# Gated merge of three chunks laid between the attention units of the next chunk, merge weights through a ring, pooling by chunk, rope tables built on the chip

### What is the reference?

```python
mod_x = jax.nn.silu(c) @ mod_w[l] + mod_b[l]
sh1, sc1, g1, sh2, sc2, g2 = jnp.split(mod_x[:, None, :], N_MOD, axis=-1)
...
h = modulate(rms_norm(x, norm1_g[l]), sh1, sc1)
proj = h @ w_in[l]
q = apply_axial_rope(rms_norm(heads(proj[..., :Q_W], N_HEADS), q_norm_g[l]), cos, sin)
k = apply_axial_rope(rms_norm(heads(proj[..., Q_W:Q_W + KV_W], N_KV_HEADS), k_norm_g[l]), cos, sin)
v = heads(proj[..., Q_W + KV_W:REST_START], N_KV_HEADS)
attn = window_attention(q, k, v, kc, vc, sink[l])
# merge_branches
a = attn @ w_attn_proj
p = multiscale_pool(pool_in, pool_w, pool_scale) @ w_pool_proj
ga, gp = jnp.split(jax.nn.sigmoid(gate_logits + gate_b), N_BRANCHES, axis=-1)
mix = (ga * a + gp * p) @ w_out
x_next = x + g1 * mix
# SwiGLU sub-layer
h = modulate(rms_norm(x_next, g), sh2, sc2)
a, b = jnp.split(h @ w_up, 2, axis=-1)
out = x_next + g2 * ((jax.nn.silu(a) * b) @ w_down)
```

### What was edited?

- Attention starts after the keys of chunk 0 and of the context and half of chunk 0's queries; the norms, keys and values of chunks 4, 1, 2 and 3 move between the first eight units, whose order is 1, 2, 0, 3.
- Merge groups of chunks 0, 1 and 2 stand in units 8 to 31, one each, beside the queries of chunks 2 and 3 and the pooling of chunks 1 to 3; chunk 3's first group is in step 32, and seven stand alone.
- The merge weights of chunks 0 and 1 and of two groups each of chunks 2 and 3 pass through a ring of eight 512 KB loads, refilled after each use; the other six stay resident.
- Pooling is done by chunk, with the 16 halo columns projected for every chunk and group.
- The rope tables are products of a row and a column factor, built on VectorE or GpSimd by chunk, instead of 2.4 MB of loads.
- 24 dot products stand beside the seven last merge groups, four to each of six; eight stand beside units 24 to 31.
- The scheduler knows activation tables (`tab`), and the priority bias of attention steps is 0 instead of 400.

```diff
-ABIAS = 400
+ABIAS = 0
+TABPEN = 90
...
+        def swap(g, e):
+            x = self.groups[g][0].tab
+            return e == "act" and x is not None and x != table[0]
...
+                    g = min(now, key=lambda x: pr[x] + (TABPEN if swap(x, e) else 0))
...
+    ropr = ropf[:, 0:72].rearrange("p (c r) -> p c r", c=2)
+    ropc = ropf[:, 72:200].rearrange("p (c r) -> p c r", c=2)
+
+    ropeT = [None] * 5
+    RO = [129.75, 133.75, 129.75, 133.75, 165.75]
+
+    def make_rope(ci):
+        n = CH[ci][1]
+        ropeT[ci] = T.tile(kb(RO[ci]), [128, 2, n], F32, "rope%d" % ci)
+        for cs in range(2):
+            for (r0, nr, o) in (((ci * 8, 8, 0),) if ci < 4 else ((32, 2, 0), (34, 2, 128))):
+                tt_any(ropeT[ci][:, cs, o:o + 64 * nr].rearrange("p (r c) -> p r c", c=64),
+                       ropr[:, cs, r0:r0 + nr].unsqueeze(2).to_broadcast([128, nr, 64]),
+                       ropc[:, cs:cs + 1, :].to_broadcast([128, nr, 64]), ALU.mult,
+                       [("ropf",)], [("rope%d" % ci, cs, o)], 0.2 + nr * 0.15, 0.12 + nr * 0.072, 2.0)
...
+        def mm(self):
+            n = self.n
+            ssb = self.ssb if self.ssb is not None else fbank()
+            self.ssb = ssb
+            for k in range(8):
+                q = nrm["sq"][k]
+                T.op("pe", lambda e, k=k, q=q: e.matmul(ps[ssb][:, :n], lhsT=ones[:], rhs=q[:, :n], start=(k == 0), stop=(k == 7)),
+                     reads=[("ones",), (nrm["q"] % k,)], writes=[PS(ssb)], inc=(k == 7), cost=n / 2330)
...
+    def norm_front(nn):
+        for k in range(8):
+            nn.sq(k)
+        nn.mm()
+        nn.root()
+
+    def norm_back(nn, r):
+        for k in r:
+            nn.hat(k)
+            nn.mod(k)
...
-    units = kv4(0) + [lambda: k_unit(4, 0), lambda: v_unit(4, 0), lambda: k_unit(4, 1)] + \
-        [(lambda ti=ti: q_unit(0, ti)) for ti in range(4)] + kv4(1) + [lambda: kc_unit(0), lambda: vc_unit(), lambda: kc_unit(1)] + \
-        [(lambda ti=ti: q_unit(0, ti)) for ti in range(4, 8)] + kv4(2)
...
+    for u in kv4(0):
         u()
-        for f in plan.get(i, ()):
-            f()
-        if i == 12:
-            xst["d"] = T.tile(kb(183.75), [128, 8, 512], F32, "xstd")
-            load_x(3, "d")
-            load_rope(3)
-            dma("pool", wpl[:], kview(wpld), ("wpl",), "wpl")
+    norm_front(nctx)
+    norm_back(nctx, range(8))
+    kc_unit(0)
+    vc_unit()
+    kc_unit(1)
+    for ti in range(4):
+        q_unit(0, ti)
...
+    def halo(cc):
+        for side in range(2):
+            if side == 0:
+                src, k0 = (hT[4][:, :, 120:128], "hT4") if cc == 0 else (hT[cc - 1][:, :, 504:512], "hT%d" % (cc - 1))
+            else:
+                src, k0 = (hT[4][:, :, 128:136], "hT4") if cc == 3 else (hT[cc + 1][:, :, 0:8], "hT%d" % (cc + 1))
...
+        b2 = fbank()
         for j in range(8):
-            T.op("pe", lambda e, j=j: e.matmul(ps[b][:, 0:16], lhsT=wpl[:, j, gi * 128:(gi + 1) * 128], rhs=hT[4][:, j, 120:136],
+            T.op("pe", lambda e, j=j: e.matmul(ps[b2][:, 0:16], lhsT=wpl[:, j, gi * 128:(gi + 1) * 128], rhs=hal[:, cc, j, :],
                                                start=(j == 0), stop=(j == 7)),
-                 reads=[("wpl",), ("hT4", j)], writes=[PS(b)], inc=(j == 7), cost=0.05)
-        T.op("dve", lambda e: e.tensor_scalar(out=u[:, 0:8], in0=ps[b][:, 0:8], scalar1=pedg[:, 0:1], scalar2=None, op0=ALU.mult),
-             reads=[PS(b), ("fcon",)], writes=[(uk, "l")])
-        T.op("dve", lambda e: e.tensor_scalar(out=u[:, LU - 8:LU], in0=ps[b][:, 8:16], scalar1=pedg[:, 1:2], scalar2=None, op0=ALU.mult),
-             reads=[PS(b), ("fcon",)], writes=[(uk, "r")])
-
-    def pl_chain(gi, cc):
+                 reads=[("wpl",), ("hal", cc, 0), ("hal", cc, 1)], writes=[PS(b2)], inc=(j == 7), cost=0.05)
...
-    c1w = [None] * 8
-    CWO = [159.75, 183.75, 199.8125, 113.75, 119.75, 125.75, 131.75, 137.75]
+
+    PART = (1, 0, 2)
+    rseq = [(cc, j, p) for cc in range(2) for j in range(8) for p in PART] + [(2, j, p) for j in range(2) for p in PART] + \
+           [(3, j, p) for j in range(2) for p in PART]
+    ring = {}
+    rnext = [0]
+
+    def ring_load():
+        if rnext[0] >= len(rseq):
+            return
+        r = rnext[0]
+        rnext[0] += 1
+        cc, j, p = rseq[r]
+        t = T.tile(kb(157.75 + 2 * ((r + 4) % 8)), [128, 8, 128], BF16, "rg%d" % r)
+        dma("pool", t[:].rearrange("p k n -> p (k n)"), c1wd[j, p], ("rg%d" % r,), "rg%d" % (r % 8))
+        ring[(cc, j, p)] = (t, "rg%d" % r)
+
+    cwr = [None] * 8
 
     def c1_load(j):
-        c1w[j] = T.tile(kb(CWO[j]), [128, 3, 8, 128], BF16, "cw%d" % j)
-        dma("pool", c1w[j][:].rearrange("p a k n -> p a (k n)"), kview(c1wd[j]), ("cw%d" % j,), "cw%d" % j)
+        cwr[j] = T.tile(kb(113.75 + 6 * (j - 2)), [128, 3, 8, 128], BF16, "cw%d" % j)
+        dma("pool", cwr[j][:].rearrange("p a k n -> p a (k n)"), kview(c1wd[j]), ("cw%d" % j,), "cw%d" % j)
+
+    def c1_weight(cc, j, p):
+        if (cc, j, p) in ring:
+            t, k = ring[(cc, j, p)]
+            return (lambda k: t[:, k, :]), (k,), ring_load
+        return (lambda k: cwr[j][:, p, k, :]), ("cw%d" % j,), (lambda: None)
...
+            w, wk, nxt = c1_weight(cc, j, 1)
+            mm(b1, w, hr, hk, [wk], 8)
+            nxt()
...
-    fill[0] = [[Q(1, 0)] + sqmm((0, 1)), sqmm((2, 3)), [qk_tail] + sqmm((4, 5)), sqmm((6, 7)) + [n3.root]]
...
-    fill[4] = [[Q(1, 4)], [PP(0, 0)], [qk_tail], [PP(0, 1)]]
-    fill[5] = [[Q(1, 5)], [PP(0, 2)], [qk_tail], [PP(0, 3)] + PC(0)]
...
-    fill[15] = [[Q(3, 5)], [Q(3, 6)], [qk_tail, Q(3, 7)], [qk_tail] + [(lambda g=g, h=h: pl_comp(g, h)) for g in range(4) for h in range(2)]]
-
-    units = [(n, jj) for n in range(16) for jj in range(2)]
...
+    fill[0] = [F(nh)] + B(nh) + KVH[:2] + [F(n1)] + B(n1) + KV1
+    fill[1] = [KVH[2], Q(0, 4), lambda: (load_x(2, "a"), load_d()), Q(0, 5), Q(0, 6), Q(0, 7)]
+    fill[2] = [F(n2)] + B(n2) + [R(2), wps_load, comp_load] + QS[1][0:2] + KV2[:2]
+    fill[3] = KV2[2:] + QS[1][2:4] + [f3] + B3
+    fill[4] = QS[1][4:8] + [qk_tail, two, R(3)] + [lambda: [halo(c) for c in range(4)]]
+    fill[5] = CP + KV3
+    fill[6] = [qk_tail, PP(0, 0), PP(1, 0), rings]
+    fill[7] = [PP(2, 0), PP(3, 0)]
+    for j in range(8):
+        fill[8 + j] = [QS[2][j]] + ([PP(j, 1)] if j < 4 else []) + [qk_tail]
+        fill[16 + j] = [QS[3][j], PP(j % 4, 2 + j // 4), qk_tail]
+        fill[24 + j] = []
+    fill[32] = []
+
+    units = [(1, 0), (2, 0), (0, 0), (3, 0), (1, 1), (2, 1), (0, 1), (3, 1)] + [(n, jj) for n in range(4, 16) for jj in range(2)]
+    JO = [2, 3, 4, 5, 6, 7, 0, 1]
...
-        if ui == 16:
-            for j in range(1, 8):
...
+        if ui == 24:
+            for j in range(2, 8):
...
-        if ui < 16:
-            f = [seq(*x) for x in fill[ui]]
-        else:
-            f = c1_groups(ui % 8, (ui - 16) // 8, fbank)
-        for i, seg in enumerate(((s[0],), (f[0],), (s[1], p0), (f[1],), (s[2], p1), (f[2],), (s[3],), (f[3],), (ptail, s[4]))):
+        n = len(fill[ui])
+        f = [list(fill[ui][n * i // 4:n * (i + 1) // 4]) for i in range(4)]
+        if ui >= 8:
+            for i, g in enumerate(c1_groups(ui % 8 if ui < 32 else JO[0], (ui - 8) // 8, fbank)):
+                f[i].insert(0, g)
+        for i, seg in enumerate(((s[0],), f[0], (s[1], p0), f[1], (s[2], p1), f[2], (s[3], ptail), f[3], (s[4],))):
             T.bias = -ABIAS if i % 2 == 0 else 0
             for g in seg:
                 g()
         T.bias = 0
-        if 16 <= ui < 32:
-            dot(ui - 16)
-            if ui % 8 == 7:
-                dot_fin(ui // 8 - 2)
+        if 24 <= ui < 32:
+            dot(ui - 24)
...
-    JO = [3, 4, 5, 6, 7, 0, 1, 2]
-    for i in range(1, 16):
-        cc, j = (2, i) if i < 8 else (3, JO[i - 8])
-        for g in c1_groups(j, cc, allb):
+    for i in range(1, 8):
+        for g in c1_groups(JO[i], 3, allb):
             g()
         if i == 1:
             load_xacc(0)
-            dot(16)
-        if i == 10:
             load_xacc(1)
-        if i == 12:
+            dot_fin(0)
+        if i == 5:
             load_xacc(2)
-        dot(16 + i)
+            load_xacc(3)
+        for d in range(4 + 4 * i, 8 + 4 * i) if i < 7 else ():
+            dot(d)
+    dot_fin(1)
```

More of the change, by code:

```diff
@@ L27 @@
 KB = 1024
-ABIAS = 400
+ABIAS = 0
+TABPEN = 90
 class Op:
-    __slots__ = ("idx", "eng", "fn", "dma", "inc", "cost", "deps", "alts", "nbytes", "grp", "ev", "waits")
+    __slots__ = ("idx", "eng", "fn", "dma", "inc", "cost", "deps", "alts", "nbytes", "grp", "ev", "waits", "tab")
     def __init__(self, idx, eng, fn, dma, inc, cost, alts, nbytes):
@@ L39, in __init__ @@
         self.waits = []
+        self.tab = None
 class Trk:
@@ L154, in engines, with late @@
             return tuple(o.alts) if o.alts else (o.eng,)
+        table = [None]
+        def swap(g, e):
+            x = self.groups[g][0].tab
```

(121 more changed lines are left out.)

197 lines of the change are left out of this document (83 added, 114 removed).

### What did one profiled run look like?

One profiled execution on the slowest core, in us unless ns is written; L12 is line 12 of the kernel. 1 busy time (PEld: TensorE's weight loads), 2 busy tenths in 40 slices (PEclk: granted clock), 3 DMA queues, 4 the chain that ended last, 5 costly groups with the idle time before them and its releaser, 6 DMA issues.

```text
span 1112.2 us, 14502 instructions; the slowest of 8 cores (1103.9 to 1112.2 us)
## 1 busy us (share of the span) xinstructions
PE 994.6 (89%) x5966; PEld 463.8 (42%) x5966; DVE 585.5 (53%) x1005; ACT 401.4 (36%) x574; POOL 196.7 (18%) x168
## 2 busy tenths in 40 slices
PE   1336887999786999999999999999999999999998
PEld 0113434444343444544444344444444444444443
DVE  4439878788986698733335782123431124411144
ACT  2236777778787456522223341110001110011100
POOL 3015532156620122000002451000000000000000
PEclk8568998999998999999999999999999999999999
DMA  9995000002249456170138206322042221022034
GB/s 246 272 279 130 20 1 1 11 1 39 33 67 183 144 173 179 58 152 1 48 105 164 44 1 91 52 38 38 1 64 41 39 38 19 1 38 38 1 133 170
DMA packets 31970, 87.77 MB, mean 79 GB/s; under 512 B 2080, under 2 KB 7200, under 8 KB 29600
## 3 DMA queue, kind: packets, MB, share of 16 engines
q0 software_dynamic: 17920, 31.16, 18.6%
q1 hardware_dynamic: 13984, 55.68, 15.2%
HBM read 109.61 MB, written 8.39 MB: 106 GB/s over the span
## 4 chain that ended last, share of the span: by engine, by line
PE 72%; DVE 14%; DMA 6%; SPq 4%; ACT 2%; issue 1%; POOL 0%; DVEq 0%; POOLq 0%; ACTq 0%
PE psall L1060 25%; PE psall L816 16%; PE psall L1074 14%; PE psall L542 5%; SPq L343 4%; DMA xsth<-xT 3%; PE psall L999 3%; DMA cw<-w_c 2%; PE psall L687 2%; PE psall L657 2%; DVE h2T L1028 2%; PE psall L724 2%; DVE pT L665 1%; DVE ta L552 1%; PE psall L582 1%; DVE hT L431 1%
## 5 line engine op out<-in xcount | busy, mean ns | idle before, releaser
L1060 PE MATMUL psall<-h2T,wu 128*128 128x512 bf16 x1408 | 304.9, 379 | 1.0 <-DVE actT L1064 0.5
L1060 PEld LDWEIGHTS psall<-h2T,wu 128*128 128x128 bf16 x1408 | 137.6, 98 | 167.6 <-DVE actT L1064 1.0
L1064 DVE TENSOR_TENSOR actT<-psall,sil 128x512 bf16<-128x512 f32 x88 | 60.8, 691 | 233.4 <-PE psall L1060 233.2
L1063 ACT ACTIVATE sil<-psall 128x512 f32<-128x512 f32 x88 | 52.6, 597 | 349.3 <-PE psall L1060 342.4
L660 ACT ACTIVATE pT<-psall 128x1024 bf16<-128x1024 f32 x160 | 155.7, 1025 | 27.6 <-PE psall L687 14.5
L1074 PE MATMUL psall<-actT,wd 128*128 128x512 bf16 x704 | 152.4, 379 | 0.0
L816 PE MATMUL psall<-hT,cw 128*128 128x512 bf16 x512 | 122.4, 382 | 6.3 <-DMA cw<-w_c 6.2
L1077 DVE SCALAR_TENSOR_TENSOR xacc<-psall,dotc,xacc 128x512 f32<-128x512 f32 x96 | 72.1, 751 | 80.0 <-PE psall L1074 80.0
L1074 PEld LDWEIGHTS psall<-actT,wd 128*128 128x128 bf16 x704 | 68.9, 98 | 83.1
L343 POOL DMA_DIRECT2D wu<-w_up_p x22 | 15.7, 715 | 390.2 <-PE psall L1060 279.8
L816 PEld LDWEIGHTS psall<-hT,cw 128*128 128x128 bf16 x512 | 48.7, 98 | 66.8 <-DMA cw<-w_c 6.7
(11 more groups left out here) (163 smaller groups left out, 1180.1 us busy)
## 6 DMA issues: line engine op xcount, KB each, us to landing
stg<-mod SPq DMA_DIRECT2D x32, 512.0 KB, 3.8
wu<-w_up_p POOLq DMA_DIRECT2D x22, 512.0 KB, 6.1
m1f<-mod SPq DMA_DIRECT2D x8, 1024.0 KB, 27.4
xacc<-xT SPq DMA_DIRECT2D x4, 2048.0 KB, 10.3
out<-xacc SPq DMA_DIRECT2D x32, 256.0 KB, 2.5
cw<-w_c POOLq DMA_DIRECT2D x8, 768.0 KB, 11.4
xsta<-xT SPq DMA_DIRECT2D x2, 2048.0 KB, 23.5
wd<-w_down POOLq DMA_DIRECT2D x2, 1792.0 KB, 16.2
```

Of the source, the lines that this page charges most:

```text
L1060: T.op("pe", lambda e, k=k, ab=ab: e.matmul(ps[bs + ab], lhsT=wu[us][:, ab, k, :], rhs=h2T[:, k, cc * 512:(cc + 1) * 512], start=(k == 0), ...
L1063: T.op("act", lambda e: e.activation(out=sil[si][:], in_=ps[bs], func=AF.Silu), reads=[PS(bs)], writes=[slk])
L1064: T.op("dve", lambda e: e.tensor_tensor(out=actT[:, fi, cc * 512:(cc + 1) * 512], in0=ps[bs + 1], in1=sil[si][:], op=ALU.mult), reads=[PS( ...
```

### What were the times without the change?

| what | before |
|---|---|
| median time of the runs | 1117.28 us |
| time of the profiled execution | 1113.71 us |
| its span on the slowest core | 1112.2 us |
| TensorE matmul busy | 994.6 us (89%) |
| VectorE busy | 585.5 us (53%) |
| ScalarE busy | 401.4 us (36%) |
| GpSimd busy | 196.7 us (18%) |
| the chain that ended last, by engine | PE 72%, DVE 14%, DMA 6%, SP queue 4%, ACT 2% |

### What did the forecast say?

VectorE was to pace stage one, ending near 230 us, and TensorE's matmuls stage two, 345 us: the merge ends near 575 instead of 592, 17 us off 1112.2 with the rest unchanged. Predicted 1100 us, range 1078 to 1124.

### What happened to the run time?

Change in run time: -0.74%.

| | before | after |
|---|---|---|
| median time | 1117.05 us | 1108.76 us (1107.89 to 1108.94) |
| ratio to before, 95% interval | | 0.9926 (0.9909 to 0.9943) |
| span of the profiled execution | 1112.2 us | 1106.3 us |
| first scores of the attention | 150.8 us | 95.6 us |
| end of the last merge group | 585.9 us | 565.3 us |

The changed kernel is faster by 8.3 us, 0.7%. Its merge ends 20.6 us earlier, and most of that is lost between there and the up projection. (The time before is given anew here, since the kernel before ran again beside the changed one.) Some executions of any kernel run several per cent longer, with half of the cores at a lower clock: times and ratios here leave them out, and where a kernel was profiled so, its rows are of a core of the other half.

A forecast was written before the change was run, and what follows sets the result against it.

The forecast's parts named there:

- Attention units with merge groups at TensorE's pace: Units 8 to 31 at 9.6 us, plus queries, pooling and seven last merge groups: 334 us, taken as 345.
- The first stage ends near 230 us, paced by VectorE: Everything up to unit 7: about 155 us of VectorE work after 60 us, at 88%, ends near 230.
- The merge ends 17 us earlier: End of the merge, ahead of the output projection: near 575 us instead of 592, 17 us won.
- The change leaves the rest alone: From the output projection to the end: 2,400 full matmuls at 217 ns, 520 us, unchanged.
- The other side: Beside the last merge groups, dot loads delay the second norm 20 us; stage one at 245, near 1135 us; slower 0.23.
- The rope tables had no price of their own: At the start, 2.4 MB of table loads leave the full queue; counted within attention's start near 90 us.
- Attention from 95.6 us instead of 150.8: Start of attention: near 90 us instead of 150.8, no longer waiting for the keys of three chunks.

### Why was the prediction right in its direction and too high in its gain?

The main cause of the 8.3 us: the change wins 20.6 us up to the end of the merge (585.9 to 565.3 us) and gives back 12 us (by the medians) to 15 us (by the profiled spans) behind it. The load of the output projection's weights is only issued when the attention's last units have released its place, at 474.1 us before and 526.1 us after. Merge work that now stands beside the attention no longer stands behind that issue: 39 us of it cover the loads, where 112 us did before. From 525 to 565 us the queues were at a share of 0.98 instead of 0.15, the output projection's weights took 49.3 us to land instead of 22.5, and TensorE waited 10.3 us for them. With the modulation's dot products moved ahead and the output weights loaded first, all loads kept, the wait was gone and the ratio to the kernel before fell from 0.9926 to 0.9847.

- **Attention units with merge groups at TensorE's pace: right.** The prediction added up 334 us of matmuls from the first merge group to the end of the merge and took 345, for waits and ScalarE's changes of activation tables. It took 335 us (230.2 to 565.3). The table changes, 32 of 1.28 us from 240 to 540 us, cost TensorE nearly nothing: it waited 1.9 us in all in that stretch, and ScalarE was busy 219 of 300 us.
- **The first stage ends near 230 us, paced by VectorE: right in the number, by luck in part.** The first merge matmul came at 230.2 us. But the prediction's 155 us of VectorE work at 88% busy, from 60 us on, give 236. VectorE did 136.4 us between 60 and 230.2 us, 80%: less work, and not at the pace that was to set the end. TensorE's largest waits from 60 to 240 us were for exponentials of ScalarE (17.6 us).
- **The merge ends 17 us earlier: 20.6 measured.** The prediction put its end at 592 before and 575 after; it was 585.9 and 565.3. This term was near enough. (The 520 us that it gave from there to the end were 526.3 before, and 541.0 after.)
- **"The change leaves the rest alone": the step that failed.** The prediction put all that comes behind the merge at no change, without a reason, and so handed on the whole gain to the end. From the end of the merge to the up projection the kernel before took 65.4 us, the changed one 78.5: 10.3 us of waiting for the output weights, and 2.9 us more inside the output projection, with a wait of 2.3 us for VectorE and a clock of 0.89 for 14.5 us. Another 1.6 us went between up and down projection (112.3 and 113.9 us); the longest wait there was 1.4 us for VectorE. 20.6 - 13.2 - 1.6 leaves 5.8 us, the difference of the profiled spans (1112.2 and 1106.3) within rounding.
- **The other side named the crowd, but another victim.** As the way to a slower kernel the prediction let 24 dot products wait for their loads and hold up the second norm for 20 us. The scheduler had already drawn most of these loads ahead, 21 of the 32 to before 524 us; the eleven that came later and the 8.4 MB of residual loads slowed the output weights instead. With the eleven late dot loads cut to an eighth the wait vanished and the ratio was 0.9854. With the residual loads put behind the output weights it vanished too, but then VectorE waited 13.0 us for the dot products' loads and TensorE for VectorE, much as the prediction feared (ratio 0.9908). It is the bytes together, not one load. The Trainium skill, DMA: Bandwidth & Descriptors, section "Queues, rings and completion order", has each DMA engine take turns between the queues it has work for, packet by packet. The trace agrees: beside each other, from 520 to 580 us, the software queue, which carries the casting weight loads, passed about as many packets as SyncE's queue, but about a quarter of its bytes. The same 2 MB landed in 18.1 to 19.2 us when the residual was held back, and in 49.3 us beside it. Two rows of the changed kernel (queue, packets, MB, share):

```profile
q1 hardware_dynamic: 1537, 11.87, 61.2%
q0 software_dynamic: 1576, 3.19, 35.2%
```

- **The rope tables had no price of their own.** The prediction folded them into the earlier start of attention. Loaded again, and nothing else, they raised the ratio from 0.9926 to 0.9990, 7 us. The first 60 us moved 261 GB/s at a share of 0.98; the three tables of five that are issued in it, 1.3 MB, are 5 us at that rate, and the first scores came 3.1 us later, the first merge matmul 5.9. Where the rest of the 7 us arises stays open.
- **Attention from 95.6 us instead of 150.8 won little or nothing by itself.** With the merge put back by one chunk and the rope tables loaded, but the attention as early as in the change, the ratio was 1.0011 (0.9980 to 1.0043). TensorE's idle time from 60 to 240 us fell only from 43.8 us before to 41.3 us after. That run also has a smaller ring of merge weights, for which TensorE waited 9.7 us (6.2 us for such weights in the kernel before), so a gain of a few us is not ruled out.
- **What the parts are worth.** Undoing the rope tables costs 0.0064, putting the merge back by one chunk (with the smaller ring) 0.0023, which is within the noise, and both 0.0085: together the whole gain. The second is small although it moves the merge's end by 26.0 us, since the longer lone merge hides the loads again and the up projection begins only 4.0 us later. Pooling by chunk, the order of the first units and the scheduler's new priorities were not undone by themselves; what each is worth is not shown.

### What carries over to other kernels?

A stretch of lone matmuls is also the cover of the loads that stand beside it. Before work is taken out of it, add up the bytes that are issued in it and divide by the rate that the queues reached when full. Here the output weights (2.1 MB as they land, which is how the rate counts them), the residual (8.4 MB) and the late dot products' loads stood against 39 us at 267 GB/s, 10.4 MB. The casting load weighs more than what it lands, as it took 18.1 us with the others held back; with 31 us for the residual at that rate the two alone make about 50 us, an estimate. The load that the next stage needs first has to be alone in the queues, or the others have to be issued where the share is low. And undoing the parts of a change one at a time, then two together, tells which part bears the gain; here the rope tables, a small part of the diff, bore 0.0064 of 0.0085.

### What did the runs show of the hardware?

A single wait of 10.3 us costs more than itself. In the changed kernel TensorE had been busy throughout, at a granted clock of 1.00, before it waited for the output weights. The clock was 0.64 over the wait, 0.89 over the next 14.5 us and 1.00 behind them: a mean between the levels of 1.2 and 2.4 GHz. The first matmuls took up to 631 ns, where most take 379. Sixty-one matmuls ended in those 14.5 us; at the 217 ns of the up projection they would have taken 13.2, so the clock cost about 1.2 us more (an estimate). Where there was no wait (dot products ahead, output weights first) the clock stayed at 1.00 from 525 to 640 us.

```profile
565.60:575.50 9.90, 0.00 (x0) 0.00 (x0) 0.48 (x1) 0.00 (x0) 1.25 (x1) 0.64 1.00 258
575.50:590.00 14.50, 14.46 (x61) 6.28 (x62) 6.82 (x11) 3.78 (x6) 0.00 (x0) 0.89 0.88 158
590.00:605.00 15.00, 15.00 (x71) 6.80 (x70) 11.16 (x16) 6.06 (x9) 7.44 (x5) 1.00 0.11 36
```
